# Two stacked models on one core: the second model's residual kept token-major, its residual products 512 columns wide, 1/rms applied to the products, and the operands' places changed

### What is the reference?

```python
def second_block(x, norm_w, ...):
    for i in range(4):
        hn = _rmsnorm(x, norm_w[i, 0])
        # i = 0, 3: retention   i = 1: convolution   i = 2: dilated attention
        m = mixer(hn)
        x = x + _rmsnorm(m, norm_w[i, 1])
        f = _swiglu_2(_rmsnorm(x, norm_w[i, 2]), ffn_w_in[i], ffn_w_out[i])
        x = x + _rmsnorm(f, norm_w[i, 3])
    return x

def _rmsnorm(x, g):
    return x * rsqrt(mean(x * x, axis=-1, keepdims=True) + 1e-6) * g

def _swiglu_2(h, w_in, w_out):
    a = h @ w_in                              # 1024 -> 2 x 2816
    return (silu(a[..., :2816]) * a[..., 2816:]) @ w_out
```

### What does the change do?

In the second model the residual is Xt, token-major: two blocks of 128 tokens by 1024 features. `enter` makes it from X once. A residual product (`gemm_t`) has the activations as the stationary side and 512 columns of weights as the moving side, in four banks (two token blocks by two halves), and its last two tiles are ordered so that the banks end one after another. `join` takes the place of both norms: mean square and norm of m in token-major form, update of Xt, 16 transposes back, and H_hi and H_lo from the unscaled x with the norm's gain. The factor 1/rms of x comes later: it is a row spread over the partitions by two products (`spread`, with the copy `Rb`) and multiplied onto the stage's outputs where they leave PSUM (`scaled_tile`, or as a scale per token in the token-major evacuations, or in the rotation tables). The second model's stages collect both halves of a tile in one bank of banks 4 to 6.

Waits for the activations' split go by chunk (`source_ready`). w_raw has five slots, w_lo is written over w_raw, w_hi has four, and SyncE loads a tile when TensorE is done with the one five before it. The convolution gives one more chunk to TensorE (CONV_V 5 to 4). The norm rows and the convolution's output bias come by DMA in row form. 192 bytes stand between Y and H_hi, and the arena starts 192 bytes after the weights mod 512. The output leaves token-major, in two halves. The diff, cut to its core:

```diff
-CONV_V = 5
+CONV_V = 4
+HI_RING = 4
+LO_RING = 5
+ALTERNATE = (0, 2, 1, 3, 4, 6, 5, 7)
...
-        norm("lat", "pre", w=4 * i)
         if i in (0, 3):
             add("ret", r=i // 3)
...
-        norm("M", "post", w=4 * i + 1)
-        norm("lat", "pre", w=4 * i + 2)
-        ffn(f"f{i}")
-        gemm_b("A", FC, "m", (f"f{i}", FC))
-        norm("M", "post", w=4 * i + 3)
+        join(4 * i + 1, 4 * i + 2)
+        ffn(f"f{i}", late=True)
+        gemm_t("A", FC, (f"f{i}", FC))
+        join(4 * i + 3, 4 * i + 4 if i < 3 else None)
...
+        w_at = -(-nc.sbuf_base // 32) * 32
+        w_raw = sb("w_raw", [P, LO_RING, TW])
+        w_lo = nc.alloc_sbuf_tensor_at("w_lo", [P, LO_RING, TW], F32R, offset=w_at)
+        w_hi = sb("w_hi", [P, HI_RING, TW], F32R)
...
+        sb("apart", [P, 48])
         H_hi = sb("H_hi", [P, C, T], F32R)
...
+        base = w_at + 192
+        while base < nc.sbuf_base:
+            base += 512
@@ sync
+            joins = {ph["at"]["t"]: plan[i + 1] for i, ph in enumerate(plan) if ph["kind"] == "gemm_t"}
...
+                if t >= LO_RING:
+                    sp.wait_ge(tile_done, t - LO_RING + 2)
+                sp.dma_start(w_raw[:, t % LO_RING, :], weights[place]).then_inc(loaded[t % LO_RING], 16)
@@ tensor
+            def spread(ph):
+
+                pe.wait_ge(x_r, ph["at"]["e"])
+                for b in range(2):
+                    last = mm(ps[:, 7, b * P:b * P + P], x_inv[:, b:b + 1].broadcast_to([P, P]), ident,
+                              start=True, stop=True)
+                last.then_inc(r_bc, 1)
...
+            def source_ready(ph, o):
+
+                at, prev = ph["at"], plan[plan.index(ph) - 1]
+                if prev["kind"] in ("attend", "ada_end"):
+                    pe.wait_ge(ot_lo, at["ot"])
+                elif prev["kind"] == "ffn_a":
+                    pe.wait_ge(f_split, RING + at["f"] - FC + 2 * o + 2)
+                elif prev["kind"] == "ret":
+                    pe.wait_ge(r_split, 8 * (at["rt"] - 1) + o + 1)
+                else:
+                    pe.wait_ge(c_lo, 2 * o + 2)
...
+            def gemm_t(ph):
+                hi, lo = src_of[ph["src"]]
+                n = ph["chunks"] // 2
+                at = ph["at"]
+                if ph["bias"]:
...
+                def products(o, k, b, fh):
+                    t = at["t"] + o
+                    tok = slice(b * P, b * P + P)
+                    cols = slice(k * D + fh * 512, k * D + fh * 512 + 512)
+                    out = ps[:, 2 * b + fh, :]
+                    begin = o == 0 and k == 0 and not ph["bias"]
+                    end = o == n - 1 and k == 1
+                    mm(out, hi[:, 2 * o + k, tok], w_hi[:, t % HI_RING, cols], start=begin, stop=False,
+                       skip_group_check=True)
+                    mm(out, hi[:, 2 * o + k, tok], w_lo[:, t % LO_RING, cols], start=False, stop=False,
+                       skip_group_check=True)
+                    return mm(out, lo[:, 2 * o + k, tok], w_hi[:, t % HI_RING, cols], start=False, stop=end,
+                              skip_group_check=True)
+
+                for o in range(n - 2):
+                    source_ready(ph, o)
+                    tile_ready(ph, 0, o)
+                    for k in range(2):
+                        for b in range(2):
+                            for fh in range(2):
+                                last = products(o, k, b, fh)
+                    last.then_inc(tile_done, 1)
+                for b in range(2):
+                    for fh in range(2):
+                        for o in (n - 2, n - 1):
+                            if b + fh == 0:
+                                source_ready(ph, o)
+                                tile_ready(ph, 0, o)
+                            for k in range(2):
+                                last = products(o, k, b, fh)
+                            if b + fh == 2:
+                                last.then_inc(tile_done, 1)
+                        if b + fh < 2:
+                            last.then_inc(m_done, 1)
...
+            def turn_x(ph):
+
+                for b in range(2):
+                    for fh in range(2):
+                        if ph["kind"] == "join":
+                            pe.wait_ge(x_t, 4 * ph["at"]["j"] + 2 * b + fh + 1)
+                        for c in range(4 * fh, 4 * fh + 4):
+                            if ph["kind"] == "join":
+                                to, of = ps[:, c // 2, (c % 2) * T + b * P:(c % 2) * T + b * P + P], \
+                                    Xt[:, b, c * P:c * P + P]
+                            else:
+                                to, of = ps[:, 2 * b + fh, (c % 4) * P:(c % 4) * P + P], X[:, c, b * P:b * P + P]
+                            last = nc.tensor.transpose(to, of, ident)
+                        last.then_inc(h_turned, 1)
+
+            def join(ph):
+                if ph["pre"] is None:
+                    return
+                pe.wait_ge(j_sq, 4 * ph["at"]["j"] + 4)
+                pe.wait_ge(j_mw, 4 * ph["at"]["j"] + 4)
+                turn_x(ph)
@@ scalar
+                if tile >= HI_RING:
+                    act.wait_ge(tile_done, tile - HI_RING + 2)
+                A(w_hi[:, tile % HI_RING, :], w_raw[:, tile % LO_RING, :], ACT.Copy).then_inc(hi_done, 1)
...
+            def mean_square(ph, b, src):
+
+                if b:
+                    act.wait_ge(x_sq, 2 * ph["at"]["e"] + 1)
+                if ph["kind"] == "join":
+                    act.wait_ge(j_sq, 4 * ph["at"]["j"] + 2 * b + 2)
+                return A(junk[:], src, ACT.Square, scale=1.0 / 32, accum_out=x_ms[:, b:b + 1]).then_inc(x_sq, 1)
+
+            def x_root(ph):
+
+                act.wait_ge(x_sq, 2 * ph["at"]["e"] + 2)
+                A(x_std[:], x_ms[:], ACT.Sqrt, bias=eps).then_inc(x_rms, 1)
...
+            def join(ph):
+                at, n = ph["at"], ph["at"]["j"]
+                A(unread[:, 30:31], eps, ACT.Sqrt)
+                for b in range(2):
+                    for fh in range(2):
+                        if b + fh < 2:
+                            act.wait_ge(m_done, 3 * n + 2 * b + fh + 1)
+                        elif fh == 0:
+                            act.wait_ge(tile_done, at["t"] + 1)
+                        else:
+                            act.wait_ge(j_mw, 4 * n + 3)
+                        if n or b:
+                            act.wait_ge(j_sq, 4 * n + 2 * b + fh - 1)
+                        act.wait_ge(x_sq, 2 * at["e"] + (b if ph["pre"] is not None else 0))
+                        A(junk[:, fh * 512:fh * 512 + 512], ps[:, 2 * b + fh, :], ACT.Square, scale=1.0 / 32,
+                          accum_out=ss[:, b, fh:fh + 1]).then_inc(j_sq, 1)
+                    act.wait_ge(j_e0, 2 * n + b + 1)
+                    act.wait_ge(j_sq, 4 * n + 2 * b + 2)
+                    A(m_std[:, b:b + 1], ss[:, b, 1:2], ACT.Sqrt, bias=e0[:, b:b + 1]).then_inc(j_std, 1)
+                    if b == 0 and ph["pre"] is not None:
+                        act.wait_ge(x_t, 4 * n + 2)
+                        mean_square(ph, 0, Xt[:, 0, :])
+                if ph["pre"] is None:
+                    return
+                for i, c in enumerate(ALTERNATE):
+                    act.wait_ge(h_turned, 4 * at["e"] + 3 + c // 4)
+                    if i % 4 >= 2:
+                        act.wait_ge(n_lo, C * at["h"] + i - 1)
+                    A(H_hi[:, c, :], ps[:, c // 2, (c % 2) * T:(c % 2) * T + T], ACT.Copy,
+                      scale=par("norm_w", ph["pre"] * C + c)).then_inc(n_hi, 1)
+                mean_square(ph, 1, Xt[:, 1, :])
+                x_root(ph)
+
+            def factor_in(ph):
+
+                act.wait_ge(r_bc, ph["at"]["sp"] + 1)
+                A(Rb, ps[:, 7, 0:T], ACT.Copy).then_inc(r_in, 1)
@@ vector
+            def x_factor(ph):
+
+                dve.wait_ge(x_rms, ph["at"]["e"] + 1)
+                V.reciprocal(x_inv[:], x_std[:]).then_inc(x_r, 1)
+
+            def enter(ph):
+                at = ph["at"]
+                for c in range(C):
+                    dve.wait_ge(n_hi, C * at["h"] + c + 1)
+                    V.scalar_tensor_tensor(out=H_lo[:, c, :], in0=X[:, c, :], scalar=par("norm_w", ph["w"] * C + c),
+                                           in1=whole(H_hi)[:, c, :], op0=ALU.mult, op1=ALU.subtract).then_inc(n_lo, 1)
+                for b in range(2):
+                    dve.wait_ge(h_turned, 4 * at["e"] + 2 * b + 2)
+                    for fh in range(2):
+                        ins = V.tensor_copy(Xt[:, b, fh * 512:fh * 512 + 512], ps[:, 2 * b + fh, :])
+                    ins.then_inc(x_here, 1)
+                x_factor(ph)
+
+            def join(ph):
+                at, n = ph["at"], ph["at"]["j"]
+                if n == 0:
+                    dve.wait_ge(x_here, 2)
+                dve.wait_ge(row_in, 16 * (n + 1))
```

(50 more changed lines are left out.)

504 lines of the change are left out of this document (290 added, 214 removed).

### Where does the old version spend its time?

The page is one execution under the profiler, slowest core; times in us unless marked ns, Lnnn a source line. Parts: engine busy times, 40 slices in busy tenths (PEclk is TensorE's granted clock), DMA queues, the critical chain, the costliest instruction groups (busy, mean ns, idle before and its releaser), DMA issues.

```text
span 3216.9 us, 52037 instructions
## 1 busy us (share of the span) xinstructions
PE 2980.7 (93%) x22864; PEld 2845.9 (88%) x22864; DVE 1540.6 (48%) x2174; ACT 1318.3 (41%) x1751; POOL 328.6 (10%) x416
## 2 busy tenths in 40 slices
PE   5889988899899999998999789999999899999998
PEld 4689986899898999988999679999899899989998
DVE  1344444544555544644446854454244444744543
ACT  3343333533555433343334543344244433343432
POOL 0001100010013110230110001000000010204010
PEclk7889988999899999998998989988599899899899
DMA  6545533455355454533553125433042255324452
GB/s 266 185 156 236 223 144 118 158 184 183 119 166 33 157 184 155 185 106 118 184 184 131 40 100 182 178 131 131 1 145 92 87 183 184 138 105 159 143 184 105
DMA packets 65409, 471.33 MB, mean 147 GB/s; under 512 B 7584, under 2 KB 7584, under 8 KB 8736
## 3 DMA queue, kind: packets, MB, share of 16 engines
q1 hardware_dynamic: 63648, 464.85, 39.9%
q0 software_dynamic: 1536, 3.15, 1.7%
HBM read 466.92 MB, written 1.05 MB: 145 GB/s over the span
## 4 chain that ended last, share of the span: by engine, by line
PE 88%; DVE 6%; ACT 2%; DMA 2%; issue 1%; POOL 1%; SPq 0%; POOLq 0%; DVEq 0%; ACTq 0%
PE ps L506 19%; PE ps L507 18%; PE ps L508 18%; PE ps L534 5%; PE ps L535 5%; PE ps L536 5%; PE ps L716 4%; PE ps L580 4%; PE ps L747 3%; PE ps L729 2%; DVE cv L1558 2%; DMA w_raw<-weights_dram 2%; PE ps L544 1%; PE ps L873 1%; PE ps L584 1%
## 5 line engine op out<-in xcount | busy, mean ns | idle before, releaser
L1221 DVE TENSOR_TENSOR w_lo<-w_raw,w_hi 128x2048 fp32r<-128x2048 f32 x389 | 894.1, 2299 | 820.7 <-ACT w_hi L937 820.1
L506 PE MATMUL ps<-H_hi,w_hi 128*128 128x256 f32 x3424 | 987.9, 289 | 45.8 <-DVE H_lo L1290 13.5
L507 PE MATMUL ps<-H_lo,w_hi 128*128 128x256 f32 x3424 | 982.6, 287 | 0.0
L508 PE MATMUL ps<-H_hi,w_lo 128*128 128x256 f32 x3424 | 982.1, 287 | 0.0
L937 ACT ACTIVATE w_hi<-w_raw 128x2048 fp32r<-128x2048 f32 x389 | 742.6, 1909 | 497.1 <-PE ps L508 459.7
L506 PEld LDWEIGHTS ps<-H_hi,w_hi 128*128 128x128 f32 x3424 | 672.4, 196 | 61.3 <-issue 34.2
L507 PEld LDWEIGHTS ps<-H_lo,w_hi 128*128 128x128 f32 x3424 | 672.3, 196 | 0.0
L508 PEld LDWEIGHTS ps<-H_hi,w_lo 128*128 128x128 f32 x3424 | 671.4, 196 | 0.0
L506 PE MATMUL ps<-A_hi,w_hi 128*128 128x256 f32 x1488 | 419.8, 282 | 27.0 <-POOL A_lo L1616 15.2
L507 PE MATMUL ps<-A_lo,w_hi 128*128 128x256 f32 x1488 | 418.3, 281 | 0.0
L508 PE MATMUL ps<-A_hi,w_lo 128*128 128x256 f32 x1488 | 417.9, 281 | 0.0
(11 more groups left out here) (193 smaller groups left out, 2941.9 us busy)
## 6 DMA issues: line engine op xcount, KB each, us to landing
w_raw<-weights_dram SPq DMA_DIRECT2D x437, 1024.0 KB, 4.8
bias_raw<-rel_bias_dram POOLq DMA_DIRECT2D x32, 96.0 KB, 5.8
consts<-consts_in_dram SPq DMA_DIRECT2D x1, 3010.0 KB, 10.9
Y<-ctx_in_dram SPq DMA_DIRECT2D x1, 1024.0 KB, 12.9
X<-x_in_dram SPq DMA_DIRECT2D x1, 1024.0 KB, 14.9
out_dram<-X SPq DMA_DIRECT2D x1, 1024.0 KB, 3.9
params<-params_in_dram SPq DMA_DIRECT2D x1, 361.0 KB, 3.1
```

Source lines behind the costliest of these rows:

```text
L506: mm(out, whi[:, cols], hi, start=first, stop=False, skip_group_check=True)
L507: mm(out, whi[:, cols], lo, start=False, stop=False, skip_group_check=True)
L508: return mm(out, wlo[:, cols], hi, start=False, stop=last, skip_group_check=True)
L1221: V.tensor_tensor(w_lo[:, slot, :], w_raw[:, slot, :], whole(w_hi)[:, slot, :], ALU.subtract).then_inc(lo_done, 1)
```

### How long did it take before?

| | us |
|---|---|
| median of 3 runs | 3218.86 |
| lowest, highest | 3180.36, 3225.8 |
| span of the profiled execution | 3216.9 |
| TensorE busy in it | 2980.7 |
| VectorE, ScalarE, GpSimd busy | 1540.6, 1318.3, 328.6 |
| mean granted TensorE clock | 0.923 |

### Did it help?

Change in run time: -7.9%.

The changed kernel runs at a median of 2986.57 us (2954.07 to 3077.54, 4 runs), the kernel before at 3222.33 us (3180.36 to 3237.25, 4 runs); the ratio, formed from the faster executions of both kernels alone, is 0.921, interval 0.9105 to 0.9315. The median lies 32 us above the forecast of 2955 us and inside its range of 2865 to 3060. The profiled execution has a span of 2952.2 us against 3216.9, 264.7 less; the forecast, made against that span, was 263. Most of its terms were off all the same, and the sum came out right because 48.9 us of the difference are a piece of luck that both kernels share.

A forecast was written before the change was run, and what follows sets the result against it. TensorE, busy 93%, bounds it through matmul spacing and gaps between stages. Terms 92 + 3 + 7.5 + 94 + 18 + 32 + 5 + 15 - 3.5 = 263 us off 3216.9 give 2955; range 2865 to 3060.

The forecast's parts named there:

- (a): Between second-model stages: joins replace seven pairs of norms, 6.0 us each (upper bound 9) against 19.2; saves 92 us.
- (e): Residual products wait for their split source by chunk: saves 32 us together, 5 of it from starts no longer slow.
- (b): Second model's ends: enter needs no 1/rms, and the last join reaches the output sooner; saves 3 and 7.5 us.
- (c): 256-wide products with H or A: the new place lowers their spacing to 113.3 ns; saves 87 and 7 us.
- (d): Residual products 512 wide instead of two halves, with 6.7 ns extra once each; saves 18 us (7 to 29).
- (f): Convolution: one chunk of taps moves from VectorE to TensorE, whose part ends at 1838; saves 5 us.
- (g): First model: two more raw-weight slots hide transfers, for instance one of 6.82 us; saves 15 us (0 to 30).
- (h): Added on the path: two small fp32 products per second-model stage for the 1/rms row; costs 3.5 us.
- I count no gain in clock: At joins: the first tile behind each still starts slow, as behind the norms, so no clock gain is counted.
- 109 ns: Rival for 256-wide products: the new place stops operand reads meeting, spacing falls near 109.2 ns; 2890 us, chance 0.28.
- the place does nothing: Rival: spacings stay at 120 and 117.9 ns, with 226.7 at 512 columns; 3060 us, chance 0.22.
- The lottery: Dilated attention halves draw slow or full clock: both slow 3003 us, both fast 2907; slow chance 0.08, shared with long joins.

The follow-up runs named there:

- experiment 2: Changed kernel with H and A back at the weights' address mod 512: profiled span 2999.6 us, 47.4 more; median 3100.81 us.
- experiment 3: Changed kernel with each 512-wide residual product as two of 256: median 3070.29 us; profiled span 71.1 us more, 2.9 without the slow attention's 68.2.
- experiment 5: TensorE alone, no model: w_lo, H_hi and H_lo at 64 combinations of places; means of 48 products from 113.8 to 120.8 ns.
- experiments 6 and 8: 6: changed kernel, eight more square roots per join, span 3097.6 us (117.5 slow attention). 8: changed kernel, four raw-weight slots, 102.1 us more (71.7 slow attention).
- experiment 7: Changed kernel with each residual product waiting for its whole source, not by chunk: span 3004.7 us, 52.5 more.
- Experiment 9: Changed kernel with 14 unread products at the start of each of three attention stages: median 2965.09 us, 2951.93 to 2969.48 in seven runs.
- experiments 1 and 5: 1: TensorE alone, no model, H at several places: least means 113.4 ns for 256 columns, 227.1 for 512. 5: see experiment 5.
- 2 and 4: 2: see experiment 2. 4: kernel before with only H and A moved 192 bytes after the weights: 3092.0 to 3166.7 us, 84 to 88 faster.
- the clock held: Kernel before with the same unread products as Experiment 9, compared with Experiment 9: medians 3182.85 against 2965.09 us, ratio 0.932.
- experiment 10: Changed kernel with five convolution chunks on VectorE instead of four: from last conv tile to conv_out 87.6 us against 80.2.

### Why was the prediction right, and where it wasn't?

The forecast of 2955 us and its 263 us are met by the profiled pair, term by term like this:

| term | forecast, us | profiled pair, us | how measured |
|---|---|---|---|
| (a) joins | 92 | 98 | gaps 134.3 to 36.2 |
| clock behind stages | 5 (in (e)) | 25 | 285 to 19 products at half clock |
| (b) both ends | 10.5 | 14 | 7.9 to 1.3 less 1.8 for transposes; 16.0 to 7.0 |
| (c) place | 94 | 52 | means of all 256-wide products; experiment 2: 47 with (d)'s share |
| (d) 512 columns | 18 | 0 | 377 to 376.8; experiment 3: 2.9 |
| (e) waits by chunk | 25 | 25 | second model 22.3 to 0.7, first 3.0 |
| (f) convolution | 6.9 with conv_out | -1.8 | 78.4 to 80.2 |
| (g) ring | 15 | 4 or less | what is left in the first model |
| (h) spread | -3.5 | -4.5 | 0.36 us behind six first tiles, 2.3 behind the first stage's |
| attention's clock | 0 | 49 | first dilated half, 110.3 to 61.4 |
| sum | 263 | 261 of 264.7 | |

(a), (b), (e) and (h) were right by their steps, but for the slow transposes that (a) allowed for, 6.0 us a join where its own fast case, 5.0, came. The bound of 9 us on a join was never near.

**(c) is the term that was mis-sized most.** The mechanism was right, that the place makes the spacing; so was 113.3 as the least value: none of the 64 combinations of experiment 5 is lower. The failed step is "I take 113.3, the best spacing that is shown at all" for every product: the earlier trace rows themselves had A at 113.3 in one stage and 117.9 in another at one place, and the prediction noted it and went on. The mean in the changed kernel is 116.05 for feature-major H and 117.3 for token-major. Half of the way from 120 to 113.3, taken from those two rows, would have been within 10 us.

**(d) failed at "6.7 ns once over 213.3".** The extra was taken from 256 columns at one place and carried to 512 at another. At place 192 it is 16 to 20 ns at 512 columns. The price depends on place and width together, and no row gave both.

**"I count no gain in clock" was refuted.** The row it rested on was true, a slow start behind 5.93 us, but TensorE did nothing in those, and I carried it to a join, whose 5.1 us hold 16 transposes. Nine profiled kernels have the joins, 63 in all. Of the 42 that last 4.98 to 5.11 us one was followed by half clock; of the seven from 5.12 to 5.55 us all were, for 3.4 us each, and so were all 14 from 6.97 to 8.06 us (experiments 6 and 8). Waits in which TensorE does nothing are followed by it much sooner: all four of 3.58 us in experiment 7, and two of the five of 2.19 us that the trace of the kernel before has from 1200 us on. The rule cited there (the Trainium skill, TensorE: Matmul & The Clock Gate, Part 4, that transposes don't count) would have made a join of 5.1 us worse than a wait of 3.58. The traces don't agree with it, though no run took the transposes out of a join. Experiment 9, where a stage full of transposes holds or loses its clock by 14 plain products, fits the rule, but doesn't isolate it either. What decides is open.

**(f)** had TensorE's part end at 1838 by the old timeline; it counted VectorE's new products in a total but didn't follow what stands ahead of the last upad, for which TensorE waits, 6.5 us in place of 1.1.

**(g)** looked for its gain in the one transfer that the earlier trace rows show. That one is gone from the chain, as forecast, but the waits of TensorE for transfers are 20.5 us after and 22.1 before, so next to nothing came of it. The slots pay in the joins, where VectorE has to be free of splits at the last product.

**The rivals.** 109 ns is out by experiments 1 and 5; "the place does nothing" by 2 and 4; 512 columns at two passes by the second line of windows after the change, 229.7 ns. (The 3025 us given for 117.9 ns everywhere is some 7 us low by its own terms: 3060 - 13100 x 0.0021 = 3032. The prediction's clock of 0.54 in the dilated half is that of a longer stretch; the earlier trace rows has 0.51.) The lottery, to which the prediction gave 48 us either way, took place, on the good side: the case "both run fast, 2907" is what happened, and the other terms were 45 us too optimistic in its place. The stage that costs more, the neighbourhood attention with 68 us, ran fast in the trace of before, so nothing there showed that it takes part.

So the number was right by two errors of about the same size, which is luck. Measured with the clock held, the forecast of 263 us was 45 too high, give or take the 5 us that the two chips leave open. The table has no row for one more stage that varies: from the last tile ahead of it to the next, the latent stream's Fourier mix and window attention took 83.6 us before and 88.1 after, and 99.3 in experiment 10. It had no unread products, and nothing here explains it.

### What carries over to other kernels?

When the lowest and the highest run of one kernel lie 1.5% apart, find the stage that does it before costing anything else: one stage with two durations is worth more than most terms of a sum, and here 14 unread products in each of three stages (7 us) took a spread of 124 us, in four runs, down to 18 in seven. Where rows show two values at what seems one condition, take neither for all; carry a measured extra only to the same width and place. And when a change adds work to an engine that runs beside the bound, look at who waits for that engine at the stage's edge (6.5 us at the convolution, 14 us behind a retention without waits by chunk, 3 us per join with one slot fewer), not at its share of the stage.
